# Two transformer-like blocks on one core: a third inverse product across halves, gates ahead of a split, layer-norm edges by halves

**Trace summary.** How to read it: one execution, slowest core, us unless ns; L and a number is a source line. 1 busy time by engine, 2 the same in 40 slices (tenths; PEclk the granted TensorE clock), 3 DMA queues, 4 the chain that set the end, 5 groups by cost and what they waited for, 6 DMA issues and landing times. The chain is left out here.

```text
span 2448.3 us, 42917 instructions
## 1 busy us (share of the span) xinstructions
PE 2381.6 (97%) x18882; PEld 2202.1 (90%) x18882; DVE 1481.1 (60%) x2008; ACT 1086.0 (44%) x1355; POOL 152.4 (6%) x177
## 2 busy tenths in 40 slices
PE   8999999999999999999999999999998999999998
PEld 8999889999999799899889989899997998998997
DVE  5457664555466755568565556755677555856554
ACT  4334733334336543364443344533465334553432
POOL 0100000020000100001110000100002000111000
PEclk9999999999999999999999999999999999999999
DMA  7756355566565365543155554555544555423553
GB/s 230 243 187 152 104 173 189 189 206 203 182 165 153 126 194 189 165 137 113 62 197 186 187 164 131 173 186 186 176 146 163 189 189 164 130 97 104 186 188 118
DMA packets 320810, 405.37 MB, mean 166 GB/s; under 512 B 48688, under 2 KB 281232, under 8 KB 320624
## 3 DMA queue, kind: packets, MB, share of 16 engines
q1 hardware_dynamic: 314960, 383.50, 49.8%
q0 software_dynamic: 5664, 19.13, 2.5%
HBM read 401.55 MB, written 1.05 MB: 164 GB/s over the span
## 5 line engine op out<-in xcount | busy, mean ns | idle before, releaser
L396 ACT CAST w_hi<-raw 128x2048 fp32r<-128x2048 f32 (+2 forms) x363 | 686.3, 1892 | 466.4 <-PE ps L411 389.7
L403 DVE TENSOR_TENSOR w_lo<-raw,w_hi 128x2048 fp32r<-128x2048 f32 (+2 forms) x363 | 813.8, 2266 | 125.7 <-ACT w_hi L396 125.4
L409 PE MATMUL ps<-aT_hi,w_hi 128*128 128x256 f32 x2840 | 810.3, 285 | 0.0
L410 PE MATMUL ps<-aT_lo,w_hi 128*128 128x256 f32 x2840 | 804.4, 283 | 0.0
L411 PE MATMUL ps<-aT_hi,w_lo 128*128 128x256 f32 x2840 | 804.3, 283 | 0.0
L409 PEld LDWEIGHTS ps<-aT_hi,w_hi 128*128 128x128 f32 x2840 | 543.3, 191 | 7.0 <-issue 1.9
L410 PEld LDWEIGHTS ps<-aT_lo,w_hi 128*128 128x128 f32 x2840 | 543.5, 191 | 4.2 <-issue 0.5
L411 PEld LDWEIGHTS ps<-aT_hi,w_lo 128*128 128x128 f32 x2840 | 543.3, 191 | 0.5
L409 PE MATMUL ps<-w_hi,h_hi 128*128 128x512 f32 x928 | 363.6, 392 | 5.7 <-DVE h_lo L1759 4.6
L410 PE MATMUL ps<-w_lo,h_hi 128*128 128x512 f32 x928 | 362.6, 391 | 0.0
L411 PE MATMUL ps<-w_hi,h_lo 128*128 128x512 f32 x928 | 361.3, 389 | 0.0
(11 more groups left out here) (371 smaller groups left out, 1904.0 us busy)
## 6 DMA issues: line engine op xcount, KB each, us to landing
raw<-in_mlp_w SPq DMA_DIRECT2D x128, 1024.0 KB, 5.4
raw<-in_ffn_wd SPq DMA_DIRECT2D x44, 1024.0 KB, 4.9
raw<-in_ffn_wg SPq DMA_DIRECT2D x43, 1024.0 KB, 5.3
raw<-in_ffn_wu SPq DMA_DIRECT2D x43, 1024.0 KB, 5.3
raw<-in_gdn_w_in SPq DMA_DIRECT2D x32, 1024.0 KB, 5.7
raw<-in_mlstm_w_in SPq DMA_DIRECT2D x12, 1024.0 KB, 5.4
raw<-in_diff_w_in SPq DMA_DIRECT2D x12, 1024.0 KB, 5.2
raw<-in_w_in SPq DMA_DIRECT2D x8, 1024.0 KB, 5.2
```

The costliest lines, as they stand in the source:

```text
L396: nc.scalar.copy(used_part(hi_slot(n), n), used_part(raw[:, n % RAW, :], n)).then_inc(hi_ready, 1)
L403: nc.vector.tensor_tensor(used_part(lo_slot(n), n), used_part(raw[:, n % RAW, :], n), used_part(hi_slot(n), n).bitcast(F32), ALU.subtract) ...
L409: nc.tensor.matmul(dst, l_hi, r_hi, start=start, stop=False)
L410: nc.tensor.matmul(dst, l_hi, r_lo, start=False, stop=False)
```

**Starting point.**

| | before |
|---|---|
| median of 3 runs | 2450.93 us |
| profiled execution | 2450.13 us, span 2448.3 us |
| TensorE matmul busy | 2381.6 us (97%) |
| TensorE weight load busy | 2202.1 us (90%) |
| VectorE busy | 1481.1 us (60%) |
| ScalarE busy | 1086.0 us (44%) |
| GpSimd busy | 152.4 us (6%) |
| granted TensorE clock, mean | 0.994 |
| HBM traffic | 164 GB/s over the span |

**Reference program.**

```python
for l in range(2):
    x = layer_norm(ALPHA * x + 0.5 * swiglu(x, ffn_wg[l, 0], ffn_wu[l, 0], ffn_wd[l, 0]), ln_g[l, 0], ln_b[l, 0])
    m = token_mix(x, w_in[l], w_out[l], ...)
    x = layer_norm(ALPHA * x + m, ln_g[l, 1], ln_b[l, 1])
    x = layer_norm(ALPHA * x + 0.5 * swiglu(x, ffn_wg[l, 1], ffn_wu[l, 1], ffn_wd[l, 1]), ln_g[l, 2], ln_b[l, 2])
```

```python
t_mat = a_mat + jnp.eye(64)                     # gated_delta_rule, a_mat strictly lower triangular
sol = lax.linalg.triangular_solve(t_mat, rhs, left_side=True, lower=True, unit_diagonal=True)
...
lfc = to_chunks(jax.nn.log_sigmoid(f_pre))      # mlstm_chunkwise
ic = to_chunks(i_pre)
bcum = jnp.cumsum(lf, axis=-1)
```

**Change tried.** In `both`, the third product of a level (`g_Y` by `g_TT`) now writes its second tile into the opposite half of the partitions, in all levels where it did not already. ScalarE first copies the two tiles of the inverse itself, signalled by a semaphore of their own, and then the transposed inverse: the first tile whole and the second in two pieces, each moved back to its half of the partitions. TensorE's `right` waits for the first semaphore, `both` for the second too.

In the mLSTM, VectorE forms the log-sigmoid one step earlier in its loop, ahead of the low part of a weight chunk.

At the five layer norms that do not lead into the second stack, VectorE's last two operations on a tile go in halves of 512 columns, with a semaphore for the first half; its other steps are put in another order; and TensorE transposes the first half of the first tile ahead of the last three matmuls of `last_rows`.

```diff
-    def last_rows(pe, chunks, turn):
+    def last_rows(pe, chunks, turn, turn_next=None):
...
                 for r in range(2):
+                    if b == 3 and q == len(chunks) - 1 and r == 1 and turn_next is not None:
+                        turn_first(pe, turn_next)
...
+    def turn_first(pe, q):
+        pe.wait_ge(ln_half.sem, ln_half.count(q, 0))
+        turn_bank(pe, x, 0, 0)
...
-            ch.link(nc.vector.scalar_tensor_tensor(out=Z[:, t, :], in0=Z[:, t, :], scalar=mv[:, t, 0:1], in1=gb[:, 0, :],
-                                                   op0=ALU.subtract, op1=ALU.mult))
+            halves = (slice(0, 512), slice(512, D)) if pre is None else (slice(0, D),)
+            for c in halves:
+                ch.mark(nc.vector.scalar_tensor_tensor(out=Z[:, t, c], in0=Z[:, t, c], scalar=mv[:, t, 0:1], in1=gb[:, 0, c],
+                                                       op0=ALU.subtract, op1=ALU.mult))
+            ch.wait()
             dve.wait_ge(ln_rstd.sem, ln_rstd.count(q, t))
-            nc.vector.scalar_tensor_tensor(out=x[:, t, :], in0=Z[:, t, :], scalar=rstd[:, t:t + 1], in1=gb[:, 1, :],
-                                           op0=ALU.mult, op1=ALU.add).then_inc(ln_done.sem, 1)
+            for c in halves:
+                nc.vector.scalar_tensor_tensor(out=x[:, t, c], in0=Z[:, t, c], scalar=rstd[:, t:t + 1], in1=gb[:, 1, c],
+                                               op0=ALU.mult, op1=ALU.add).then_inc((ln_done if c.stop == D else ln_half).sem, 1)
+        if pre is None:
+            for a in range(2):
+                summed_up(0, a)
+                spread(0, a)
+            normed(0)
+            summed_up(1, 0)
+            turned_vector(dve, xpass, 0, 0)
+            spread(1, 0)
+            summed_up(1, 1)
+            turned_vector(dve, xpass, 0, 1)
+            spread(1, 1)
+            normed(1)
+            for half in range(2):
+                turned_vector(dve, xpass, 1, half)
...
-            if u == 4:
+            if u == 3:
                 dve.wait_ge(ml_ln.sem, 1)
                 dve.wait_ge(ml_cap.sem, 1)
                 nc.vector.scalar_tensor_tensor(out=lnf[:], in0=raw_g[:, :, 8:16], scalar=0.0, in1=absf[:], op0=ALU.min,
...
-                    done(inv_t, TT * (v - 1) + t)
+                    done(inv_n, TT * (v - 2) + t)
...
         def both(v):
             for t in range(TT):
                 done(inv_ys, TT * (v - 1) + t)
+                done(inv_t, TT * (v - 1) + t)
             if v < LEVELS - 1:
                 quarters((4, 5), g_TT, lambda r, t, h: g_Y[r, t, h, :], (0, 1))
-            quarters((6, 7), g_Y, lambda r, t, h: g_TT[r, t, h, :], (0, v == LEVELS - 1)).then_inc(inv_z.sem, 1)
+            quarters((6, 7), g_Y, lambda r, t, h: g_TT[r, t, h, :], (0, 1)).then_inc(inv_z.sem, 1)
...
         def inverse_copied(v):
+            done(inv_z, v - 1)
+            if v < LEVELS - 1:
+                for t in range(TT):
+                    nc.scalar.copy(g_T[:, t, :, :], ps[:, 4 + t, :].rearrange("p (h c) -> p h c", c=CHUNK)).then_inc(inv_n.sem, 1)
+            whole = slice(0, P)
             for t in range(TT):
-                done(inv_z, v - 1)
-                if v < LEVELS - 1:
-                    nc.scalar.copy(g_T[:, t, :, :], ps[:, 4 + t, :].rearrange("p (h c) -> p h c", c=CHUNK))
-                nc.scalar.copy(g_TT[:, t, :, :], ps[:, 6 + t, :].rearrange("p (h c) -> p h c", c=CHUNK)).then_inc(inv_t.sem, 1)
+                for r, o in zip(CK, CK[::-1]) if t and v < LEVELS - 1 else ((whole, whole),):
+                    last = nc.scalar.copy(g_TT[o, t, :, :], ps[r, 6 + t, :].rearrange("p (h c) -> p h c", c=CHUNK))
+                last.then_inc(inv_t.sem, 1)
```

More of the change, by code:

```diff
@@ L310, in two_block_model @@
     ln_done = signal("ln_done", TT)
+    ln_half = signal("ln_half_done", TT)
     turned = signal("turned_by_pe", 2 * TT)
@@ L474, in open_stage @@
         if not edge["early"]:
-            turn_tile(pe, edge, 0)
+            turn_tile(pe, edge, 0, 1 if edge.get("begun") else 0)
         if n == 0:
@@ L604, in hidden_rows, with hidden_last_rows @@
         rows_product(pe, n, h_hi[:, s % 3, :], h_lo[:, s % 3, :], first=s == 0)
-    def hidden_last_rows(pe, order, n0, hid0, turn):
+    def hidden_last_rows(pe, order, n0, hid0, turn, turn_next=None):
         last_rows(pe, [(n0 + order.index(("rows", s)), h_hi[:, s % 3, :], h_lo[:, s % 3, :],
-                        lambda s=s: pe.wait_ge(hid_lo, hid0 + s + 1)) for _, s in order[-2:]], turn)
+                        lambda s=s: pe.wait_ge(hid_lo, hid0 + s + 1)) for _, s in order[-2:]], turn, turn_next)
     def ffn_bank(kind, s):
@@ L624, in ffn_tensor @@
                              between=(lambda: turn_hidden(pe, hid0, 0, 4)) if (kind, s) == ("gate", 1) else None)
-        hidden_last_rows(pe, FFN_ORDER, n0, hid0, 3 * l + 2 * j)
+        hidden_last_rows(pe, FFN_ORDER, n0, hid0, 3 * l + 2 * j, 3 * l + 2 * j if (l, j) != (DEPTH - 1, 1) else None)
     def ffn_scalar(act, l, j):
@@ L701, in mlp_vector, with turn_tile @@
                 split_low(dve, n0 + u + 3)
-    def turn_tile(pe, edge, t):
+    def turn_tile(pe, edge, t, first=0):
         if "ready" in edge:
             edge["ready"](pe, t)
-        for half in range(2):
+        for half in range(first, 2):
             if "half_ready" in edge:
@@ L778, in normed @@
                 dve.wait_ge(gain_landed, gain_count("ln", q))
-            else:
+            elif pre is not None:
                 turned_vector(dve, xpass, 0, 1)
-            ch.link(nc.vector.scalar_tensor_tensor(out=Z[:, t, :], in0=Z[:, t, :], scalar=mv[:, t, 0:1], in1=gb[:, 0, :],
-                                                   op0=ALU.subtract, op1=ALU.mult))
-            dve.wait_ge(ln_rstd.sem, ln_rstd.count(q, t))
-            nc.vector.scalar_tensor_tensor(out=x[:, t, :], in0=Z[:, t, :], scalar=rstd[:, t:t + 1], in1=gb[:, 1, :],
-                                           op0=ALU.mult, op1=ALU.add).then_inc(ln_done.sem, 1)
+            halves = (slice(0, 512), slice(512, D)) if pre is None else (slice(0, D),)
[3 more added lines that the diff above has]
+            ch.wait()
+            dve.wait_ge(ln_rstd.sem, ln_rstd.count(q, t))
+            for c in halves:
[15 more added lines that the diff above has]
+                turned_vector(dve, xpass, 1, half)
+            dve_steps[0] = ch.n
+            for k in (3, 4):
+                split_low(dve, n_last + k)
+            return
         for a in range(2):
@@ L1148, in mix_tensor @@
         last_rows(pe, [(n1 + 2, pair(aT_hi, 3), pair(aT_lo, 3), lambda: pe.wait_ge(mixT_lo.sem, mixT_lo.count(l, 2))),
-                       (n1 + 3, pair(aT_hi, 1), pair(aT_lo, 1), lambda: pe.wait_ge(mixT_lo.sem, mixT_lo.count(l, 3)))], 3 * l + 1)
+                       (n1 + 3, pair(aT_hi, 1), pair(aT_lo, 1), lambda: pe.wait_ge(mixT_lo.sem, mixT_lo.count(l, 3)))], 3 * l + 1, 3 * l + 1)
     def probs(e):
@@ L2359, in two_block_model @@
     inv_y, inv_ys, inv_z, inv_t = (gp("inverse_right", LEVELS), gp("inverse_right_set", TT * (LEVELS - 1)),
-                                   gp("inverse_both", LEVELS - 1), gp("inverse_set", TT * LEVELS))
+                                   gp("inverse_both", LEVELS - 1), gp("transposed_inverse_set", TT * LEVELS))
+    inv_n = gp("inverse_set", TT * (LEVELS - 2))
     gd_kbe, gd_kst, gd_qe = gp("beta_k_decayed", TT), gp("state_keys", TT), gp("q_decayed", 4)
@@ L3044, in opening_edge @@
     def opening_edge():
-        return dict(xpass=0, src=x, scaled=False, early=False, ready=lambda pe, t: pe.wait_ge(x_landed[t], 16))
+        return dict(begun=False, xpass=0, src=x, scaled=False, early=False, ready=lambda pe, t: pe.wait_ge(x_landed[t], 16))
     def norm_edge(q, xpass):
-        return dict(xpass=xpass, src=x, scaled=False, early=False, ready=lambda pe, t: pe.wait_ge(ln_done.sem, ln_done.count(q, t)))
+        return dict(xpass=xpass, src=x, scaled=False, early=False, begun=True,
+                    half_ready=lambda pe, t, half: pe.wait_ge((ln_half, ln_done)[half].sem, (ln_half, ln_done)[half].count(q, t)))
     def prenorm_edge(q, xpass):
```

**After the run.** The kernel needs nearly the same time, 0.47% less.

The kernel after takes 2438.27 us (median of 5 runs, 2436.75 to 2440.9) against 2450.83 for the kernel before, a ratio of 0.9953 with a 95% interval of 0.9938 to 0.9967. Ratios here are estimated from all runs, so they differ a little from the quotient of two medians, and microseconds saved are worked out from them: 11.5 us here (8.1 to 15.2). Measured again on another occasion the ratio was 0.9963 (0.9950 to 0.9976). The profiled execution took 2440.9 us, span 2439.1; it is the slowest of its five; in its opening, ahead of any changed line, TensorE waits 3.9 us for the first low weights, where it was 3.2 before. TensorE is busy 97% as before, with a mean granted clock of 0.995.

What follows compares the result with a forecast made beforehand. TensorE, busy 97% of the span, was taken to bound the kernel. Terms 7.8 + 2.7 + 4.5 = 15.0 us off 2450.9, with half a microsecond taken back, gave 2436.5 us; range 2433.5 to 2441.5.

Steps and rivals of the forecast that it cites:

- The mLSTM wait: mLSTM gates: making the gate value before VectorE's weight split removes 2.7 of TensorE's 2.9 us wait.
- The inverse: Triangular inverse: crossed third product takes 0.99 us, not 1.96; 0.97 us less in four levels of two layers, 7.8 us.
- The expected new wait for ScalarE's fifth copy: Triangular inverse: main forecast expected no new wait; the slower case had about 0.6 us at each of eight levels.
- The layer-norm edges: Five layer-norm edges: early first transposes remove 0.9 of TensorE's 1.39 us wait at each, 4.5 us in all.
- less 0.5: Whole kernel: half a microsecond taken back from the summed gain for new small waits.
- The rival: Crossed product stays 1.96 us, copy waits 0.6 us, last rows stall 0.9 us: about 2457 us; chance slower 0.02.

**Why the total held while its three terms did not.**

**What made the kernel faster.** Two of the three parts did. With the log-sigmoid alone formed ahead of the weight split the kernel took 0.9981 of the time before (0.9972 to 0.9990), by the ratio 4.65 us less. With the inverse alone it took 0.9986 (0.9976 to 0.9995), 3.4 us less. With the layer-norm edges alone it took 1.0001 (0.9993 to 1.0010). The largest single cause is the mLSTM's wait and the fall of TensorE's clock behind it: in the trace before, 2.87 us and some 3.3 us, 6.1 in all. The shorter inverse took 4.6 us off the traces. The timed intervals of these two overlap, and in another trace the fall cost only 1.7 us, so their order is not certain.

**The mLSTM wait: right, and too small.** The prediction took 2.7 of the 2.9 us that TensorE waited for the gate value. The whole wait went, and the clock came with it. In the kernel before TensorE stood idle for 2.87 us, and over the 7 us that follow the granted clock was 0.53, close to the 1.2 GHz level of its two; 35 matmuls ran there. With the step alone TensorE did not stop, the clock was 1.00 (2.4 GHz), and 57 ran. That is worth 7.00 x 0.47 = 3.3 us by the rows, and by the starts of the same matmuls (18882 in each trace) this place is 6.13 us shorter in each of five traces with the step than in the trace before. The wait and the fall came together in all runs: in the three traces with the wait (before, inverse alone, edges alone) the clock was 0.53, 0.76 and 0.57 behind it, and in the five traces without it no fall follows. The Trainium skill, "TensorE: Matmul & The Clock Gate", Part 1 (What's actually happening), says that a gate holds TensorE's clock at half when it is not active and activity releases it; the trace agrees. The timed gain of 4.65 us has an interval of 2.4 to 6.9 and does not by itself part 2.9 from 6; the clock's rows do that.

**The inverse: the mechanism right, the term too large.** The forecast was 0.97 us at each of eight levels, 7.8 us. It took a crossed product for 0.99 us, from a row that counts 60 of the 64 matmuls; the whole product takes 1156.79 - 1155.69 = 1.10 us in the kernel before:

```profile
1155.69 1.16 PE L2491 MATMUL ps<-ws 64*64 64x64 f32 x64
1156.79 0.39 PE L409 MATMUL ps<-aT_hi,w_hi 128*128 128x256 f32 x1
```

That slip is small: an undisturbed level did fall from 2.95 to 2.03 us, 0.92 us, since the crossed third product keeps all four quarters of the array at work. The Trainium skill, "TensorEngine Tiling (Array Packing)", Overview, says that four 64x64 tiles can work independently, and here the time agrees. What failed is the step that the crossed product would run at the pace of the 64-matmul products at every level. In the kernel after, four of the eight stretches stop for 0.28 to 0.41 us, 110 to 125 matmuls in, waiting for nothing that the profile shows, and take 2.53 to 2.75 us in place of 2.03; in a fifth level the column sums just behind the stretch stop for 0.23 us. Counted up to the next weight product the eight levels went from 28.9 to 24.3 us, 4.6 us in place of 7.8.

The best reading is that instructions ran out. The stops come after 110, 119, 125 and 120 matmuls of the same four levels in both traces of the whole change and with the inverse alone. An uncrossed stretch stopped once too (0.78 us after 114 matmuls), and with four transposes or eight column sums put into the middle of the stretch none showed a stop inside it. The packets of the instruction queue fit this: in the kernel after one starts within 0.3 us of the start of each of the four stretches that stop, and TensorE goes on 1.35 to 1.49 us after it has landed; of the other four, two have no such packet, one has the stop just behind it, and one has a packet and no stop. The run with the stretch parted also halves its length, so another limit on long runs of small matmuls isn't excluded. The Trainium skill, "Runtime: NRT & Kernel Launch", Instruction fetch mechanics, says that instructions are fetched in blocks of 16 KiB while earlier ones run, and that the cost is mostly hidden; in this trace the instruction queue moved 2.44 MB in 149 packets, 16.4 KB each, which agrees, but at 15 ns per matmul (110 in 1.85 us, less the last one's 0.22) the cost does show, if this reading holds. The expected new wait for ScalarE's fifth copy stayed away, as forecast.

**The layer-norm edges: wrong.** The forecast was 0.9 us at each of five edges, 4.5 us. The first part of it held: TensorE's wait before the next stage's first product fell from 1.39 to 0.34 us. It was given back some 5 us later. The step that failed is the reading that the edge ends with the first tile. The second tile's `x` is what the edge waits for in the end. TensorE, now earlier, waits 0.48 to 0.65 us for it at each edge, where before it came to the second tile without a wait (at the first edge 0.3 us after `x` was there), and the second tile's transposes, whose two halves are now released apart, take 1.32 us in place of 1.04. VectorE's chain for that tile had become longer at the same time. From the end of the first tile's `x` to that of the second it took 207.80 - 201.00 = 6.80 us before and 209.35 - 201.76 = 7.59 us after: 0.59 us go to a wait for ScalarE's copy of the first half, which VectorE now takes up earlier in its order, and each operation split in halves takes 1.41 us in place of 1.28. With one statistics operation of 0.68 us left out of the second tile's norm, all five waits for the second tile went, and by the starts of the same matmuls each edge became 0.80 to 0.96 us shorter than in the kernel before, where the edges alone had left four of the five within 0.1 us of it. That kernel took 2434.32 us, where the whole change took 2438.28 beside it; the intervals of the two overlap, so the traces carry this. VectorE's norm of the second tile sets the end of these edges.

**The total.** The sum was 7.8 + 2.7 + 4.5, less 0.5, and gave 2436.5 us (2436.4 by its own figures); 2438.27 was measured. Two terms were too large by about 3 and 4.5 us and one too small by about 3.4, the clock. With 4.6, 6.1 and nothing the traces account for 10.7 us (9.2 where the fall of the clock is a short one), where the sum has 14.5 and the two measurements gave 11.5 and 9.1. That the time came out within 2 us is in part luck: the errors went opposite ways, and the second measurement's interval (5.9 to 12.2 us less) does not reach the 14.5. The rival, in which the early transposes hold up the last rows and TensorE waits for the copies, did not come.

**What to carry to other kernels.**

A wait of the bounding engine is worth its length plus what it leaves behind: look at the granted clock of the microseconds after it before choosing which wait to remove. Where a second tile follows shortly behind the first, a gain at the first counts only as far as the chain that makes the second is shortened too. And a run of very short instructions should be priced as a whole stretch, not per instruction, since a shorter run may never meet the limit that a longer one meets.

**What was not expected of the hardware.**

A stop of 2.87 us was enough for the clock to fall behind it in each of three traces, at a cost of 1.7 to 3.3 us (7.00 us at 0.76 and at 0.53). Shorter stops did it only sometimes. In each of the two first-stack mixers TensorE has the same wait of 1.9 us for ScalarE. The windows view of the two mixers, before and then after:

```profile
300.00:410.00 110.00, 105.58 (x722) 96.00 (x721) 63.72 (x71) 45.22 (x47) 5.93 (x7) 0.97 0.53 173
720.00:830.00 110.00, 105.86 (x917) 95.17 (x917) 73.32 (x222) 68.74 (x148) 2.73 (x3) 1.00 0.51 132
```
```profile
300.00:410.00 110.00, 106.12 (x740) 96.58 (x739) 65.18 (x77) 47.18 (x52) 5.83 (x7) 1.00 0.53 173
720.00:830.00 110.00, 105.88 (x891) 93.96 (x889) 71.27 (x220) 68.61 (x148) 2.72 (x3) 0.97 0.48 125
```

The clock fell at the first mixer in one execution and at the second in the other, though that wait is the same in both kernels. Each fall costs about 110 x 0.03 = 3.3 us, so falls that come or stay away can make up much of the spread between executions (2444.01 to 2451.35 us over 27 runs of the kernel before). The times fit: the four of these runs below 2446 us have a mean granted clock of 0.996, the others of 0.992 to 0.994.

The other surprise is that TensorE can stand still in straight-line work with no engine to wait for, most likely for its instructions: 0.27 to 0.88 us over the traces here, in stretches of more than a hundred matmuls of about 15 to 23 ns each.
